# Rotary partner rows swapped as blocks of 32 by SyncE instead of row by row by GpSimd, and a norm sum issued three blocks earlier

## The diff under test

The rows of a head are no longer interleaved with their partners when the weights are laid out. A partner now stands 32 rows away, so a swap is four copies of 32 contiguous rows. SyncE issues them, in the order of its program: each swap stands behind the load of a weight tile (t = 99 + 4 + n, and 195 or 289 + 5 + n), with the waits that GpSimd had. GpSimd's block is gone. The norm sum of the raw feed-forward stands behind block 3 of its first tile instead of block 6. Tables, gains and weight layouts follow the new order of rows.

```diff
+MLA_T, SECOND_T = 99, (195, 289)
...
-def paired(w, half):
+def halves_apart(w):
     n = w.shape[0]
-    return w.reshape(n, -1, 2, half).transpose(0, 1, 3, 2).reshape(n, -1)
+    return w.reshape(n, -1, 2, 2, 16).transpose(0, 1, 3, 2, 4).reshape(n, -1)
...
+            def swap_halves(to, dst, landed):
+                for b in range(4):
+                    other = 32 * (b ^ 1)
+                    sp.dma_start(to[32 * b:32 * b + 32, :], AF[other:other + 32, dst:dst + NX]).then_inc(*C.out(landed, 16))
+
+            def swap(dst, made, turned):
+                sp.wait_ge(sems["tail_made"], made)
+                r = turned % 2
+                if turned >= 2:
+                    sp.wait_ge(sems["rope_made"], turned)
+                swap_halves(ROTATED[r], dst, f"rot_in{r}")
+
+            def swap_for(t):
+                n = t - MLA_T - 4
+                if n == 0:
+                    sp.wait_ge(sems["kpe_made"], 1)
+                    swap_halves(KPE_TURNED, KPE0, "kpe_in")
+                if 0 <= n < 4:
+                    swap(mla[n]["rope"], n + 1, n)
+                for l in range(2):
+                    n = t - SECOND_T[l] - 5
+                    if 0 <= n < 18 and second[n].get("rope") is not None:
+                        swap(second[n]["rope"], MLA_TAILS + 18 * l + n + 1, 4 + ROPES * l + sum(s.get("rope") is not None for s in second[:n]))
...
             for t in range(3, N_TILES):
                 load(t)
...
+                swap_for(t)
...
-        @block.gpsimd
-        def _(pool):
-            C = Counts(sems)
-            def swap_rows(to, dst, landed):
-                for row in range(2):
-                    pool.dma_start(to[row:P:2, :], AF[1 - row:P:2, dst:dst + NX]).then_inc(*C.out(landed, 16))
-            def swap(dst, made, turned):
-                pool.wait_ge(sems["tail_made"], made)
-                if turned >= 2:
-                    pool.wait_ge(sems["rope_made"], turned)
-                swap_rows(ROTATED[turned % 2], dst, f"rot_in{turned % 2}")
...
-                    linear(1, segs, hi, lo, "free_v", 4, progress("raw_done", 8), between=lambda k: norm_sum(segs) if k == 6 else None)
+                    linear(1, segs, hi, lo, "free_v", 4, progress("raw_done", 8), between=lambda k: norm_sum(segs) if k == 3 else None)
...
-                dve.wait_ge(*C.next("kpe_in" if key else f"rot_in{r}", 32))
+                dve.wait_ge(*C.next("kpe_in" if key else f"rot_in{r}", 64))
```

More of the change, by code:

```diff
@@ L63, in constants, with rotary @@
     gla[:, PC_BWD:PC_BWD + P] = i[:, None] >= i[None, :]
-    def rotary(angle):
+    def rotary(half, angle):
         t = np.zeros((P, PC), np.float32)
         two = np.concatenate([angle, angle]).astype(np.float64)
-        sign = np.where(i % 2 == 0, -1.0, 1.0)[:, None]
+        sign = np.where(np.arange(P) % (2 * half) < half, -1.0, 1.0)[:, None]
         t[:, PC_COS:PC_COS + NX] = np.cos(two)
@@ L76, in constants @@
     inv = (np.float32(10000.0) ** (-np.arange(16, dtype=np.float32) / np.float32(16))).astype(np.float32)
-    where = np.where((f // 32)[:, None] == 0, (tok // 64)[None, :], (tok % 64)[None, :]).astype(np.float32)
-    axial = rotary(where * inv[f % 32 // 2][:, None])
+    where = np.where((f // 16 % 2)[:, None] == 0, (tok // 64)[None, :], (tok % 64)[None, :]).astype(np.float32)
+    axial = rotary(32, where * inv[f % 16][:, None])
     inv2 = (np.float32(1.0) / np.float32(10000.0) ** (np.arange(0, 64, 2, dtype=np.float32) / np.float32(64))).astype(np.float32)
-    plain = rotary(tok.astype(np.float32)[None, :] * inv2[f // 2][:, None])
+    plain = rotary(32, tok.astype(np.float32)[None, :] * inv2[f % 32][:, None])
     plain[:, PC_MASK:PC_MASK + P] = np.where(i[None, :] >= i[:, None], 0.0, -1e30)
@@ L126, in two @@
     return np.concatenate([w[:, c0:c0 + 64], w[:, c1:c1 + 64]], axis=1)
-def paired(w, half):
+def halves_apart(w):
     n = w.shape[0]
-    return w.reshape(n, -1, 2, half).transpose(0, 1, 3, 2).reshape(n, -1)
-def second_columns(w, m):
-    return columns(w, m * P) if m == 5 or m > 13 else paired(columns(w, m * P), 32)
+    return w.reshape(n, -1, 2, 2, 16).transpose(0, 1, 3, 2, 4).reshape(n, -1)
 def apart(a, b):
@@ L163, in weight_tiles @@
     t += [(8, P, lambda g, c=m * P: columns(g["mla_w_down"][0], c)) for m in range(5)]
-    t += [(8, P, lambda g: paired(two(g["mla_w_down"][0], 640, 640), 16))]
-    t += [(3, P, lambda g, c=j * 384 + 128: paired(two(g["mla_w_uq"][0], c, c + 192), 16)) for j in range(4)]
+    t += [(8, P, lambda g: halves_apart(two(g["mla_w_down"][0], 640, 640)))]
+    t += [(3, P, lambda g, c=j * 384 + 128: halves_apart(two(g["mla_w_uq"][0], c, c + 192))) for j in range(4)]
     t += [(3, P, lambda g, c=h * 192: columns(g["mla_w_uq"][0], c)) for h in range(8)]
@@ L170, in weight_tiles @@
     for l in range(2):
-        t += [(8, P, lambda g, l=l, c=j * 64: paired(two(g["w_in_2"][l], c, c + 256), 32)) for j in range(4)]
-        t += [(8, P, lambda g, l=l, m=m: second_columns(g["w_in_2"][l], m)) for m in range(4, 18)]
+        t += [(8, P, lambda g, l=l, c=j * 64: two(g["w_in_2"][l], c, c + 256)) for j in range(4)]
+        t += [(8, P, lambda g, l=l, c=m * P: columns(g["w_in_2"][l], c)) for m in range(4, 18)]
         for part in range(2):
@@ L210 @@
     ("kn_nope", 1, lambda g: g["mla_k_norm"][:, 0:128]),
-    ("qn_rope", 1, lambda g: paired(twice(g["mla_q_norm"][:, 128:192]), 16)),
-    ("kn_rope", 1, lambda g: paired(twice(g["mla_k_norm"][:, 128:192]), 16)),
+    ("qn_rope", 1, lambda g: halves_apart(twice(g["mla_q_norm"][:, 128:192]))),
+    ("kn_rope", 1, lambda g: halves_apart(twice(g["mla_k_norm"][:, 128:192]))),
     ("conv_w", 264, lambda g: g["ffn_conv_w"].reshape(-1, P)),
@@ L216 @@
     ("g_ffn", 16, lambda g: g["g_ffn_2"].reshape(-1, P)),
-    ("qn_a", 2, lambda g: paired(twice(g["qn_a_2"]), 32)), ("kn_a", 2, lambda g: paired(twice(g["kn_a_2"]), 32)),
-    ("qn_b", 2, lambda g: paired(twice(g["qn_b_2"]), 32)), ("kn_b", 2, lambda g: paired(twice(g["kn_b_2"]), 32)),
+    ("qn_a", 2, lambda g: twice(g["qn_a_2"])), ("kn_a", 2, lambda g: twice(g["kn_a_2"])),
+    ("qn_b", 2, lambda g: twice(g["qn_b_2"])), ("kn_b", 2, lambda g: twice(g["kn_b_2"])),
     ("lq1", 2, lambda g: padded(g["lq1_2"])), ("lk1", 2, lambda g: padded(g["lk1_2"])),
@@ L533, in load_block @@
                 sp.dma_start(ada_block(b), A["ada"][b]).then_inc(*C.out(f"block_in{b % held}" if b < MIX_BLOCKS else f"late_in{b % 2}", 16))
+            def swap_halves(to, dst, landed):
[19 more added lines that the diff above has]
+                        swap(second[n]["rope"], MLA_TAILS + 18 * l + n + 1, 4 + ROPES * l + sum(s.get("rope") is not None for s in second[:n]))
+            mla, second = mla_specs(QN0, QR0, MK0, MV0), second_specs(QA0, KA0, VA0, QB0, KB0, VB0)
             for t in range(3):
```

## The program it belongs to

```python
def apply_axial_rope(x, cos, sin):        # latent attention
    xr = x.astype(jnp.float32).reshape(*x.shape[:-1], 2, 2, ROPE_FREQS)
    x1, x2 = xr[..., 0, :], xr[..., 1, :]
    out = jnp.stack([x1 * cos - x2 * sin, x1 * sin + x2 * cos], axis=-2)
    return out.reshape(x.shape).astype(x.dtype)

def apply_rope(x, cos, sin):              # the two last layers
    x1, x2 = jnp.split(x.astype(jnp.float32), 2, axis=-1)
    return jnp.concatenate([x1 * c - x2 * s, x2 * c + x1 * s], axis=-1)

h = rmsnorm_2(x, g_ffn[l])                # feed-forward of the two last layers
gate, val = jnp.split(jnp.einsum('bsd,df->bsf', h, w_up[l]), 2, axis=-1)
```

## Baseline

| | |
|---|---|
| time, median of 3 runs | 2994.23 us (2992.47 to 2995.74) |
| the profiled execution: its time, its span | 2995.74 us, 2993.9 us |
| mean granted TensorE clock | 0.987 |
| busy: TensorE, VectorE, ScalarE, GpSimd | 2853.1, 1736.5, 1188.5, 33.9 us |
| chain that ended last: TensorE, VectorE, ScalarE, DMA | 83%, 6%, 5%, 2% |
| weight tile of 256 KB, SyncE, issue to landing | 2.6 us (median of 32) |
| swap of GpSimd, issue to landing | 2.0 us (median of 60) |
| one issue of SyncE (modulation weights) | 328 ns (median of 24) |

### Its profile

One profiled execution on the slowest core, in us unless ns is written; L12 is line 12 of the kernel. 1 busy time (PEld: TensorE's weight loads), 2 busy tenths in 40 slices (PEclk: granted clock), 3 DMA queues, 4 the chain that ended last, 5 costly groups with the idle time before them and its releaser, 6 DMA issues.

```text
span 2993.9 us, 37016 instructions
## 1 busy us (share of the span) xinstructions
PE 2853.1 (95%) x14390; PEld 2406.2 (80%) x14390; DVE 1736.5 (58%) x2575; ACT 1188.5 (40%) x1780; POOL 33.9 (1%) x66
## 2 busy tenths in 40 slices
PE   5999889999999898999999999889999999899999
PEld 4998789999999776777888876568888765578887
DVE  4755747764774444446546568756455588665453
ACT  3225624321332374434324345553233454543231
POOL 0000000000000000000000010000000010000000
PEclk9999999999999999999999999999999999999999
DMA  6531023343342121012322321022223221133233
GB/s 268 197 108 41 1 67 113 127 131 102 127 129 68 45 63 34 1 60 85 105 87 98 99 98 61 26 74 99 99 94 106 97 77 37 40 99 104 87 99 106
DMA packets 72846, 266.17 MB, mean 89 GB/s; under 512 B 8736, under 2 KB 12448, under 8 KB 71776
## 3 DMA queue, kind: packets, MB, share of 16 engines
q1 hardware_dynamic: 69696, 255.68, 25.9%
q0 software_dynamic: 2976, 8.13, 0.7%
HBM read 253.55 MB, written 2.10 MB: 85 GB/s over the span
## 4 chain that ended last, share of the span: by engine, by line
PE 83%; DVE 6%; ACT 5%; issue 4%; DMA 2%; SPq 0%; ACTq 0%; DVEq 0%
PE psum L619 72%; ACT temps L1167 3%; DVE arena L1616 2%; DVE row_stats L1616 2%; PE psum L917 2%; PE psum L1117 1%; DMA arena<-in_ada_first 1%; ACT arena L1167 1%; DMA w_raw<-in_weights 1%; PE psum L1091 1%; PE psum L925 1%; PE psum L945 1%; ACT w_hi L1167 1%; DVE temps L1616 1%; PE psum L1104 1%
## 5 line engine op out<-in xcount | busy, mean ns | idle before, releaser
L619 PE MATMUL psum<-arena_r,w_hi 128*128 128x512 f32 (+1 forms) x7640 | 2081.2, 371 | 34.6 <-DVE arena_r L1616 26.6
L619 PEld LDWEIGHTS psum<-arena_r,w_hi 128*128 128x128 f32 x7640 | 1388.9, 189 | 246.2 <-issue 66.2
L619 PE MATMUL psum<-arena_r,w_lo 128*128 128x512 f32 (+1 forms) x3820 | 1262.5, 366 | 0.0
L1616 DVE TENSOR_TENSOR w_lo<-w_raw,w_hi 128x1024 fp32r<-128x1024 f32 (+4 forms) x383 | 456.5, 1192 | 586.4 <-ACT w_hi L1167 585.9
L619 PEld LDWEIGHTS psum<-arena_r,w_lo 128*128 128x128 f32 x3820 | 707.5, 188 | 84.8
L1167 ACT ACTIVATE w_hi<-w_raw 128x1024 fp32r<-128x1024 f32 (+4 forms) x383 | 394.5, 1030 | 667.7 <-DMA w_raw<-in_weights 667.4
L1616 DVE SCALAR_TENSOR_TENSOR temps<-psum,vectors,temps 128x511 f32<-128x511 f32 (+1 forms) x264 | 162.0, 655 | 64.0 <-ACT temps L1167 61.9
L1167 ACT ACTIVATE temps<-temps 128x512 f32<-128x512 f32 (+2 forms) x203 | 133.1, 658 | 139.4 <-DVE temps L1616 137.2
L1167 ACT ACTIVATE arena<-psum 128x768 f32<-128x768 f32 (+1 forms) x132 | 95.2, 727 | 174.8 <-PE psum L1104 63.5
L1167 ACT ACTIVATE arena_r<-temps 128x512 fp32r<-128x512 f32 (+1 forms) x103 | 70.7, 686 | 153.1 <-DVE temps L1616 153.1
L1616 DVE TENSOR_TENSOR arena_r<-temps,arena_r 128x512 fp32r<-128x512 f32 (+1 forms) x103 | 78.1, 759 | 69.7 <-ACT arena_r L1167 69.7
(11 more groups left out here) (179 smaller groups left out, 2033.7 us busy)
## 6 DMA issues: line engine op xcount, KB each, us to landing
w_raw<-in_weights SPq DMA_DIRECT2D x259, 512.0 KB, 3.3
w_raw<-in_weights SPq DMA_DIRECT2D x64, 704.0 KB, 4.0
arena<-in_ada SPq DMA_DIRECT2D x56, 512.0 KB, 3.6
modulation_weights<-in_ada SPq DMA_DIRECT2D x24, 512.0 KB, 3.6
arena<-in_ada_first SPq DMA_DIRECT2D x4, 2048.0 KB, 24.1
w_raw<-in_weights SPq DMA_DIRECT2D x32, 256.0 KB, 2.6
modulation_weights<-arena POOLq DMA_DIRECT2D x60, 128.0 KB, 2.0
X<-in_xt SPq DMA_DIRECT2D x1, 3072.0 KB, 13.0
```

The costliest lines, as they stand in the source:

```text
L619: last = mm(lin_at(t, segs, slots, upper)[:, s:s + m], w[:, c], x(k, s, m), start=(k == 0 and a == 0), stop=(k == n_k - 1 and a == 2))
L1616: op(*args, **kw).then_inc(*C.out(signal))
```

## A guess before measuring

TensorE was taken to set the end, with 83% of the chain of waits. 2994.2 + 10.5 (latent rope stage) + 1.2 (norm sum), less about 1 caught up, gave 3005 us, range 2999 to 3011.

## Timing with the edit

The edit cost 0.74% of the run time.

The kernel became slower: 3016.61 us (median of 4 runs, 3014.57 to 3019.88) against 2994.29 us. The ratio is 1.0074, 95% interval 1.0061 to 1.0086, so 22 us were lost where about 11 were forecast.

What follows compares the result with a forecast made beforehand.

Steps and rivals of the forecast that it cites:

- 1 caught up: Whole kernel: about 1 us of the added time was to be caught up, taken off the forecast sum.
- Copies that were off the path: GpSimd's copies, issued two steps ahead of the rotation that reads them: removing them returns nothing.
- The ring in the rope stage: Latent attention: third swap makes tile 106 4.5 us late, fourth holds tile 107 some 6 us more; 10.5 in the sum.
- The norm sum: First tile of two feed-forwards: sum moved from block 6 to 3 ends the tile 0.6 us later, twice, +1.2.
- The prediction's other half: Raw feed-forwards: the inverse root comes earlier, but TensorE waits for nothing behind it.
- The band stages: Two band stages: a swap's inputs are ready before SyncE reaches it, so 0 us.

## Review

### Why the prediction had the main cause right and the sizes wrong

**What cost the time.** A swap is the copy of a rotation's rows with partners exchanged. The main cause is that SyncE, which issues the weight loads in program order, now stands in front of swaps whose inputs aren't ready. With the five swaps of the latent attention (the key's and the four of the queries) moved to GpSimd alone, and nothing else undone, the kernel took 3001.88 us instead of 3016.61: 14.7 of the 22.3 us. The norm sum of the feed-forwards put back behind block 6, alone, took off 4.9 us (3011.74). The two weren't undone together; if their gains add up, 2.7 us are left. Of these 1.3 are in the first band stage by the traces (the same VectorE operation is 12.2 us late at its start and 13.4 at its end); the rest isn't split further, and is of the size of what stretches at half clock move from run to run.

**The steps that failed.** Two terms of the forecast sum were too small: 10.5 us less 1 caught up for the rope stage of the latent attention, which lost 17.5, and 1.2 us for the earlier norm sum, which cost 4.5 to 4.9 because the granted clock fell at the stop ahead of it.

**Copies that were off the path give nothing back: right.** The prediction said that GpSimd's copies were off the path, so that taking them away returns nothing. No gain from taking GpSimd's 33.9 us away or from the new row order is seen in the traces. With GpSimd issuing the same blocks of 32 rows in the latent attention, that stage took as long as before, to 0.1 us.

**The ring in the rope stage: right in kind, too small in size.** The prediction said that the third swap holds back weight tile 106 until a rotation is done, and that the fourth needs a rotation which stands behind that tile's split, its drain and its norm. That is what happened, but for the drain and the norm, which are those of the tile ahead of 106 and stand behind the split of 106 in ScalarE's program: ScalarE waited 7.92 and 7.81 us for tiles 106 and 107, and with two more buffers, which take the wait for the rotation away, the kernel took 3006.88 us, 9.7 less. But the term was put at 10.5 us, less 1 caught up, and the stage lost 17.5. Three parts of it were mis-sized; together they make 7.5 of the 8.0 us between. A block copy was priced at 0.33 us, the issue time of a large load; it took 0.59, so a swap kept SyncE 2.41 us instead of 1.3, twice. The swaps ahead of the third (the key's and two of the queries) were counted as free; their twelve issues and their waits sent the loads of tiles 104 and 105 out 2.9 and 3.8 us late, and the rotation that the third swap needs ended 2.1 us later for it. And about 1 us was to be caught up, while between VectorE's split of tile 107 and the end of the stage another 2.2 us were lost. Later 2.7 us came back, where the kernel before has a stretch at half clock and this one has none; the prediction did not count on that, so its miss is 2.7 us smaller by luck.

**The norm sum: the order right, its price not.** The prediction gave 0.6 us to each of the two feed-forwards whose first tile multiplies unnormed rows: TensorE stops for the squares at block 3, and the sum and the blocks left then run as before. It didn't count that the clock can fall at the stop. TensorE stopped for 2.48 us, and from then the granted clock was 0.50 for 3.4 us, so that the four multiplications of the sum took 1.79 and 1.92 us a pair instead of 1.02: each feed-forward lost 2.2 to 2.3 us. With the stop filled by ten useless multiplications the clock stayed at 1.00, the pairs took 1.12 and 1.02, and each of the two feed-forwards lost 0.7 us. The stop alone doesn't settle it: with the latent attention's swaps on GpSimd, TensorE stopped for 2.49 us in the second feed-forward, the clock stayed at 1.00, and the loss was 0.8 us. What tells that stop from the five at which the clock fell wasn't found.

The prediction's other half held: it said that the inverse root comes earlier and brings nothing. With the stop filled, what follows the root came 1.4 us earlier against the rows ahead of it, and nothing was gained. In the changed kernel it came 0.15 us later, since the sum at half clock used up the lead.

This is of the kind that the Trainium skill's page "TensorE: Matmul & The Clock Gate" tells of in "Part 1: The HAM clock gate": the default is the throttled clock, and "activity releases the throttle". The traces agree in direction: 0.50 at the stop of 2.48 us, 1.00 where the stop was filled; but 1.00, too, at one of the six stops that weren't filled.

**The band stages: put at 0, and nearly so.** These are the attention stages of the two last layers. The swaps' inputs are ready when SyncE reaches them there: it issues a swap 0.1 us after the load ahead of it. In the five traces after the change and of the experiments, an operation at the end of the first band stage is 0.8 to 1.3 us later, against the kernel before, than one at its start; over the second it is between 0.4 us earlier and 1.4 us later. What makes it wasn't tried; in one pair of rows ScalarE's wait for a weight tile goes from 1.18 to 1.68 us.

**The range.** 2999 to 3011 us came from one chain through two tiles, with every issue at its best price. A ring that passes through several engines and a queue multiplies such an error: each of its two turns pays it again.

### What to carry to other kernels

Work that waits for a late producer doesn't belong in the queue that feeds the weights, however cheap it is: what it costs is not its own time but the time until the next load gets out, and if its producer stands behind work on that load's data, every turn pays the whole round. Before moving a transfer to another queue, look up in the trace when its inputs are ready and when the queue gets there, and price the issue by a transfer of the same kind. Work put at a place where it must wait costs TensorE the stop and, at times, the clock behind it.

### What the runs showed of the hardware

- Issuing a copy of 32 rows from SBUF to SBUF kept SyncE 0.59 us (median of 120), a weight load 0.33 us; in the rope stage a load right behind a swap kept it 0.58 to 0.67. On GpSimd the same copy took 0.50 us to issue (median of 16).
- Of the four copies of 64 KB that make a swap on SyncE, each landed in 2.6 us (median); of the two of 128 KB on GpSimd each had taken 2.0. The Trainium skill, page "DMA: Bandwidth & Descriptors", section "Rules for kernel authors", advises one transfer over 128 partitions rather than two to disjoint halves of them, since both go over the same 16 engines. The trace agrees in direction alone: the issuing engine and the row order changed too, and no run made a swap in one transfer.
- The same section says that spreading DMAs over issuing engines doesn't help bandwidth and only saves issue time on the sequencers. Here that, with the order of the waits in each sequencer, was worth 14.7 us.
- At the stop of TensorE ahead of the earlier norm sum (2.47 to 2.49 us) the granted clock fell to 0.50 five times and stayed at 1.00 once, in three traces; in the trace before it stayed at 1.00 through the two stops of 1.79 and 1.78 us.
